# Retention q and k: rotated into a zero-padded tile and transposed by DMA, with a dense state product per head pair

## The edit

The rotation of a main chunk now writes q and k into a tile of 1024 columns per slot (`qkp`), zeroed once, in which each pair of heads appears twice: in the half r = 0 with only its first head filled in, in the half r = 1 with only its second. Stage R becomes one DMA transpose of this tile (eight blocks of 128) into `qkT`, and stands earlier in `order`; the TensorE transposes and the three copies from PSUM are gone. KV adds two products of 128 columns per pair into one 128x128 block, and one operation per pair decays the state and adds the block. The prefix keeps its own q and k tiles, now inside the PT tiles of the second slot. The causal multiply, the matmuls' number in scT and OR and all other stages are as before.

```diff
-    order=[..., ("tload", -3, -4), ("M", None, 2), ("store", None, 4), ("GF", 2, None),
-           ..., ("G", 1, None), ("R", None, 0), ("SC", None, 0),
+    order=[..., ("tload", -3, -4), ("R", None, 0), ("M", None, 2), ("store", None, 4), ("GF", 2, None),
+           ..., ("G", 1, None), ("SC", None, 0),
...
-    qk, b_qk = slots("qk", 4, [128, 512], BF16)
-    kT, b_kT = slots("kT", 2, [128, 2, 128], BF16)
-    qTp = [[sb(f"qTp{i}_{r}", [128, 2, 128], BF16) for r in range(2)] for i in range(2)]
+    qkp_all = sb("qkp", [128, 2 * 1024 + 128], BF16)
+    qkp = [qkp_all[:, i * 1024:(i + 1) * 1024] for i in range(2)]
+    qkT, b_qkT = slots("qkT", 2, [128, 8, 128], BF16)
...
+    qk_pre = [PT[1][i // 2][:, (i % 2) * 512:(i % 2 + 1) * 512] for i in range(4)]
...
+            q0 = (c % 2) * 1024
+            o5 = qkp_all[:, q0:q0 + 1152].rearrange("p (r x) -> p r x", r=2)[:, :, 0:512].rearrange(
+                "p r (a x) -> p a r x", a=4)
+            oo = [o5[:, :, :, t * 32:(t + 1) * 32] for t in range(2)]
...
     def st_R(c):
-        s2 = c % 2
-        bank, bb = alloc("A")
-        pb = bank.bitcast(BF16)
-        for j in range(4):
-            S.add("pe", lambda e, j=j: e.transpose(pb[:, j * 128:(j + 1) * 128], qk[c % 4][:, j * 128:(j + 1) * 128],
-                                                   ident_bf[:]),
-                  reads=[b_qk[c % 4], b_const], writes=[bb])
-        S.add(cp(kT[s2][:].rearrange("p a b -> p (a b)"), pb[:, 256:512]), reads=[bb], writes=[b_kT[s2]])
-        for r in range(2):
-            S.add(cp(qTp[s2][r][r * 64:(r + 1) * 64, :, :].rearrange("p a b -> p (a b)"),
-                     pb[r * 64:(r + 1) * 64, 0:256]),
-                  reads=[bb], writes=[b_qTp[s2]])
+        S.add("sp", lambda e: e.dma_start_transpose(out=qkT[c % 2][:], in_=qkp[c % 2]),
+              reads=[b_qk[c % 2]], writes=[b_qkT[c % 2]], dmaq=f"tq{c % 2}", cost={"sp": 1.25, "dma": 4.0})
...
     def st_KV(c):
...
-        for j in range(2):
-            S.add("pe", lambda e, j=j: e.matmul(bank[:, j * 256:(j + 1) * 256],
-                                                lhsT=qk[c % 4][:, 256 + j * 128:256 + (j + 1) * 128], rhs=rvv[:, j],
-                                                start=True, stop=True),
-                  reads=[b_qk[c % 4], b_rv[c % 3]], writes=[bb])
-        kv = bank.rearrange("p (j x) -> p j x", j=2)
-        S.add(tt(Sst[:].rearrange("p a b -> p (a b)"), Sst[:].rearrange("p a b -> p (a b)"), cdtab[:], ALU.mult),
-              reads=[b_S, b_constB], writes=[b_S])
-        for r in range(2):
-            S.add("dve", lambda e, r=r: e.tensor_tensor(out=Sst[r * 64:(r + 1) * 64, :, :],
-                                                        in0=Sst[r * 64:(r + 1) * 64, :, :],
-                                                        in1=kv[r * 64:(r + 1) * 64, :, r * 128:(r + 1) * 128],
-                                                        op=ALU.add),
-                  reads=[bb, b_S], writes=[b_S])
+            for r in range(2):
+                q = r * 2 + j
+                S.add("pe", lambda e, j=j, r=r, q=q: e.matmul(
+                    bank[:, j * 128:(j + 1) * 128], lhsT=qkp[c % 2][:, r * 512 + (2 + j) * 128:r * 512 + (3 + j) * 128],
+                    rhs=rv[c % 3][:, q * 128:(q + 1) * 128], start=(r == 0), stop=(r == 1)),
+                    reads=[b_qk[c % 2], b_rv[c % 3]], writes=[bb])
+        for j in range(2):
+            S.add("dve", lambda e, j=j: e.scalar_tensor_tensor(
+                out=Sst[:, j, :], in0=Sst[:, j, :], scalar=cdtab[:, j * 128:j * 128 + 1], in1=bank[:, j * 128:(j + 1) * 128],
+                op0=ALU.mult, op1=ALU.add), reads=[bb, b_S, b_constB], writes=[b_S])
```

More of the change, by code:

```diff
@@ L30 @@
     pools={"A": [0, 1, 2, 7], "B": [3, 4, 5, 6]},
-    order=[("T", None, -1), ("load", -9, -3), ("tload", -3, -4), ("M", None, 2), ("store", None, 4), ("GF", 2, None),
-           ("PV", None, 1), ("OR", None, 1), ("KV", None, 1), ("O", None, 3), ("G", 1, None), ("R", None, 0), ("SC", None, 0),
+    order=[("T", None, -1), ("load", -9, -3), ("tload", -3, -4), ("R", None, 0), ("M", None, 2), ("store", None, 4), ("GF", 2, None),
+           ("PV", None, 1), ("OR", None, 1), ("KV", None, 1), ("O", None, 3), ("G", 1, None), ("SC", None, 0),
            ("T", -2, None), ("P", -1, -1), ("scT", None, 0), ("P2", -1, -1),
@@ L428, in build_program @@
     rotw, b_rotw = slots("rotw", 1, [128, 512], F32)
-    qk, b_qk = slots("qk", 4, [128, 512], BF16)
-    kT, b_kT = slots("kT", 2, [128, 2, 128], BF16)
-    qTp = [[sb(f"qTp{i}_{r}", [128, 2, 128], BF16) for r in range(2)] for i in range(2)]
-    b_qTp = [Buf(f"qTp{i}") for i in range(2)]
+    qkp_all = sb("qkp", [128, 2 * 1024 + 128], BF16)
+    qkp = [qkp_all[:, i * 1024:(i + 1) * 1024] for i in range(2)]
+    b_qk = [Buf(f"qk{i}") for i in range(2)]
+    qkT, b_qkT = slots("qkT", 2, [128, 8, 128], BF16)
     rv, b_rv = slots("rv", 3, [128, 512], BF16)
@@ L440, in build_program @@
     b_PT = [[Buf(f"PT{i}_{u}") for u in range(2)] for i in range(2)]
+    qk_pre = [PT[1][i // 2][:, (i % 2) * 512:(i % 2 + 1) * 512] for i in range(4)]
+    b_qk_pre = [Buf(f"qkpre{i}") for i in range(4)]
     sqq, b_sqq = slots("sqq", 1, [128, 512], BF16)
@@ L488, in alloc_pair @@
         return ps_all[:, i * 512:(i + 2) * 512], [b_bank[i], b_bank[i + 1]]
-    qnames = ["pe", "act", "dve", "pool", "const", "constB", "cs0", "cs1", "dkt", "th0", "th1", "tm0", "tm1"]
+    qnames = ["pe", "act", "dve", "pool", "const", "constB", "cs0", "cs1", "dkt", "th0", "th1", "tm0", "tm1", "tq0", "tq1"]
     qnames += [f"ws{i}" for i in range(NST)]
@@ L556, in build_program @@
         memset_all(Vaug[i], 2.0, b_Vaug[i])
-    for i in range(2):
-        for r in range(2):
-            memset_all(qTp[i][r], 0.0, b_qTp[i])
+    S.add("pool", lambda e: e.memset(qkp_all[:], 0.0), writes=b_qk)
     for t, b in zip(xs + yy, b_xs + b_yy):
@@ L728, in ev_rot @@
         if nqk == 2:
-            t3, q3 = tbx(c), c % 4
+            t3, b_o = tbx(c), b_qk[c % 2]
         else:
-            t3 = q3 = (c // 2) % 4
+            t3 = (c // 2) % 4
+            b_o = b_qk_pre[t3]
         src = bank[:, 0:512].rearrange("p (g t i) -> p g t i", g=8, t=2)
@@ L738, in ev_rot @@
         w = rotw[0][:, 0:wd].rearrange("p (g t i) -> p g t i", g=ng, t=2)
-        o = qk[q3][:, w0:w0 + wd].rearrange("p (g t i) -> p g t i", g=ng, t=2)
+        if nqk == 2:
+            q0 = (c % 2) * 1024
+            o5 = qkp_all[:, q0:q0 + 1152].rearrange("p (r x) -> p r x", r=2)[:, :, 0:512].rearrange(
+                "p r (a x) -> p a r x", a=4)
+            oo = [o5[:, :, :, t * 32:(t + 1) * 32] for t in range(2)]
+            spl = lambda v: v.rearrange("p (a r) i -> p a r i", r=2)
+        else:
+            o5 = qk_pre[t3][:, 0:wd].rearrange("p (g t i) -> p g t i", g=ng, t=2)
+            oo = [o5[:, :, t, :] for t in range(2)]
+            spl = lambda v: v
         S.add("dve", lambda e: e.tensor_tensor(out=u, in0=src, in1=cC.unsqueeze(2).to_broadcast([128, ng, 2, 32]),
@@ L745, in ev_rot @@
               reads=[bb, b_tb[t3]], writes=[b_rotw[0]])
[L746 to L749, removed]
+        S.add(tt(oo[0], spl(u[:, :, 0, :]), spl(w[:, :, 1, :]), ALU.subtract),
+              reads=[b_rotu[0], b_rotw[0]], writes=[b_o])
+        S.add(tt(oo[1], spl(w[:, :, 0, :]), spl(u[:, :, 1, :]), ALU.add),
+              reads=[b_rotu[0], b_rotw[0]], writes=[b_o])
     def ev_rv(c, bank, bb, c0=0):
@@ L875, in st_SC @@
                                                                     bias=negC[s2][:, 0:1], scale=ATT_SCALE),
-                  reads=bb + [b_negC[s2]], writes=[b_PT[s2][blk]])
+                  reads=bb + [b_negC[s2]], writes=[b_PT[s2][blk]] + (b_qk_pre if c == NP + 1 else []))
             if first:
@@ L890, in st_scT @@
                 S.add("pe", lambda e, j=j, r=r, q=q: e.matmul(
-                    bank[:, q * 128:(q + 1) * 128], lhsT=kT[s2][:, j, :], rhs=qTp[s2][r][:, j, :], start=True, stop=True),
-                    reads=[b_kT[s2], b_qTp[s2]], writes=[bb])
+                    bank[:, q * 128:(q + 1) * 128], lhsT=qkT[s2][:, r * 4 + 2 + j, :], rhs=qkT[s2][:, r * 4 + j, :],
+                    start=True, stop=True), reads=[b_qkT[s2]], writes=[bb])
         S.add("dve", lambda e: e.tensor_tensor(out=scD[s2][:], in0=bank, in1=causal[:], op=ALU.mult),
@@ L926, in st_KV @@
         bank, bb = alloc("B")
-        rvv = rv[c % 3][:].rearrange("p (r j e) -> p j r e", r=2, j=2)
         for j in range(2):
-            S.add("pe", lambda e, j=j: e.matmul(bank[:, j * 256:(j + 1) * 256],
-                                                lhsT=qk[c % 4][:, 256 + j * 128:256 + (j + 1) * 128], rhs=rvv[:, j],
-                                                start=True, stop=True),
-                  reads=[b_qk[c % 4], b_rv[c % 3]], writes=[bb])
-        kv = bank.rearrange("p (j x) -> p j x", j=2)
```

(18 more changed lines are left out.)

## What the kernel has to compute

```python
q = rotate_pairs(q, cos, sin)
k = rotate_pairs(k, cos, sin) * (RET_QK_DIM ** -0.5)
...
# intra-chunk: (Q K^T * D) V
sc = jnp.einsum('bnchd,bnmhd->bnhcm', q, k) * decay_in[None, None]
o_inner = jnp.einsum('bnhcm,bnmhe->bnche', sc, v)
# per-chunk state contribution, decayed to the chunk end
kv_chunk = jnp.einsum('bnmhd,bnmhe,hm->bnhde', k, v, k_dec).astype(jnp.float32)

def step(state, kv):
    return state * chunk_decay[None, :, None, None] + kv, state
...
o_cross = jnp.einsum('bnchd,bnhde,hc->bnche', q, prev, q_dec)
o = (o_inner + o_cross).astype(jnp.float32).reshape(B, S, RET_HEADS, RET_V_DIM)
```

## Baseline

| what | value |
|---|---|
| time, median of 3 runs | 671.64 us |
| the profiled execution: time; span of its slowest core | 673.29 us; 671.7 us |
| TensorE (PE) busy | 607.1 us, 90% |
| VectorE (DVE) busy | 525.8 us, 78% |
| ScalarE (ACT) busy | 414.8 us, 62% |
| GpSimd (POOL) busy | 204.3 us, 30% |
| chain that ended last, share of PE | 78% |
| DMA queue, share of 16 engines | 50.4% |

### Profiler output for the unedited kernel

The page is one execution under the profiler, slowest core; times in us unless marked ns, Lnnn a source line. Parts: engine busy times, 40 slices in busy tenths (PEclk is TensorE's granted clock), DMA queues, the critical chain, the costliest instruction groups (busy, mean ns, idle before and its releaser), DMA issues.

```text
span 671.7 us, 19097 instructions; the slowest of 8 cores (661.8 to 671.7 us)
## 1 busy us (share of the span) xinstructions
PE 607.1 (90%) x5059; PEld 372.0 (55%) x5059; DVE 525.8 (78%) x1047; ACT 414.8 (62%) x732; POOL 204.3 (30%) x264
## 2 busy tenths in 40 slices
PE   0697869797899999999999999999999999999974
PEld 0464646555555555566555556566555655555541
DVE  0687877556678888888888888788888888888874
ACT  4776877564446756766666567666676675665532
POOL 2644432212212323322322322323333332332230
PEclk9997879798899999999999999999999999999978
DMA  7999997723324444535625446637356353414113
GB/s 191 337 311 337 325 307 226 248 64 80 80 64 111 110 113 126 131 77 133 135 65 159 111 99 124 128 95 131 101 130 147 101 132 101 112 49 111 49 48 110
DMA packets 89337, 94.14 MB, mean 140 GB/s; under 512 B 68624, under 2 KB 69008, under 8 KB 89232
## 3 DMA queue, kind: packets, MB, share of 16 engines
q1 hardware_dynamic: 89232, 92.93, 50.4%
HBM read 59.88 MB, written 16.78 MB: 114 GB/s over the span
## 4 chain that ended last, share of the span: by engine, by line
PE 78%; DMA 5%; issue 5%; DVE 5%; ACT 4%; POOL 2%; SPq 1%; DVEq 0%; POOLq 0%; ACTq 0%
PE ps L708 34%; PE ps L1018 16%; PE ps L714 11%; PE ps L871 4%; PE ps L948 2%; PE ps L904 2%; DMA dkt<-dk_pre 2%; DMA fg_rep_s<-fg_rep 2%; PE ps L701 1%; DMA wstage<-w_o 1%; PE ps L994 1%; PE ps L990 1%; ACT PT L874 1%; PE ps L929 1%; PE ps L849 1%
## 5 line engine op out<-in xcount | busy, mean ns | idle before, releaser
L708 PE MATMUL ps<-Wa,hT 128*128 128x512 bf16 (+2 forms) x1032 | 169.5, 319 | 2.2 <-DVE hT L512 2.2
L708 PEld LDWEIGHTS ps<-Wa,hT 128*128 128x128 bf16 x1032 | 89.8, 100 | 59.9 <-issue 2.6
L708 PE MATMUL ps<-Wb,hT 128*128 128x512 bf16 x512 | 115.7, 379 | 1.9 <-ACT sqk L771 1.9
L1018 PE MATMUL ps<-Wo,mixT 128*128 128x512 bf16 x512 | 116.0, 380 | 0.0
L880 POOL TENSOR_SCALAR_AFFINE_SELECT PT<-PT 128x1024 bf16<-128x1024 bf16 x63 | 81.2, 1301 | 52.3 <-ACT PT L874 52.3
L1001 POOL TENSOR_TENSOR gns<-gns,neghalf 128x4 f32<-128x4 f32 x32 | 33.0, 1031 | 174.8 <-DVE gns L999 174.7
L1018 PEld LDWEIGHTS ps<-Wo,mixT 128*128 128x128 bf16 x512 | 50.3, 98 | 54.6 <-issue 1.0
L708 PEld LDWEIGHTS ps<-Wb,hT 128*128 128x128 bf16 x512 | 48.5, 98 | 56.1 <-issue 2.9
L874 ACT ACTIVATE PT<-ps,negC 128x1024 bf16<-128x1024 f32 x64 | 71.1, 1113 | 4.3 <-DVE negC L782 3.8
L680 ACT ACTIVATE junk<-xs 128x1025 bf16<-128x1025 f32 x64 | 67.5, 1055 | 2.7 <-DMA xs<-x_all 1.3
L714 PEld LDWEIGHTS ps<-hT,Wb 128*128 128x128 bf16 x1024 | 63.9, 102 | 5.7 <-issue 2.5
(11 more groups left out here) (126 smaller groups left out, 1009.3 us busy)
## 6 DMA issues: line engine op xcount, KB each, us to landing
xs<-x_all SPq DMA_DIRECT2D x64, 512.0 KB, 8.3
out<-yy SPq DMA_DIRECT2D x32, 512.0 KB, 3.1
wstage<-w_r SPq DMA_DIRECT2D x16, 640.0 KB, 11.5
tb<-tabs SPq DMA_DIRECT2D x32, 256.0 KB, 4.6
wstage<-w_o SPq DMA_DIRECT2D x8, 512.0 KB, 7.1
wstage<-w_k SPq DMA_DIRECT2D x2, 512.0 KB, 6.6
gate<-cs_pre SPq DMA_DIRECT2D x2, 512.0 KB, 13.0
fg_rep_s<-fg_rep SPq DMA_DIRECT2D x1, 512.0 KB, 11.5
```

What stands on the lines that cost most here:

```text
L708: S.add("pe", lambda e, kb=kb: e.matmul(bank[:, c0:c0 + n], lhsT=hT[c % 2][:, kb * 128:(kb + 1) * 128], rhs=W[:, kb, w0:w0 + n], start=(kb ...
L1018: S.add("pe", lambda e, kb=kb, bank=bank, half=half: e.matmul(bank[:, 0:512], lhsT=mixT[s2][:, kb * 128:(kb + 1) * 128], rhs=Wo[:, kb, hal ...
```

## On the chip

Change in run time: -0.93%.

The changed kernel takes 665.13 us (median of 5 runs) against 671.64 us before: a ratio of 0.9907, 95% interval 0.9887 to 0.9927.

A forecast was written before the change was run, and what follows sets the result against it. TensorE, busy 99.73 of 100 us, was taken to set the main part's pace. Taking 7.4 us of transposes off 671.6 us, with nothing for KV, copies, update or DMA, gave 664.2 us; predicted 664.5 us, range 657 to 675.

The forecast's parts named there:

- The main term: Main part, TensorE's stream: removing the four transposes saves 0.23 us a chunk, 7.4 us in 32 chunks.
- KV gains nothing on TensorE: KV products, main part: two of 256 columns take 0.22 us; four of 128 are as many columns, so no gain.
- They buy slack, not time: Main part: three PSUM copies and the shorter state update leave ScalarE and VectorE, which don't set the pace; no time gained.
- The sum: Whole kernel: 671.6 us less 7.4 us for the transposes, with no wait expected, gives 664.2 us.
- The DMA transpose that replaces them adds no wait: Each main chunk: 13.0 us available for an issue and a landing of about 3.4 us, so no wait expected.
- the 0.65 of my estimate: Main part: DMA share of 0.54 holds two transposes per chunk; a third should take it to about 0.65.
- The forecast way to lose: Scheduler books 4.0 us per DMA transpose, misorders VectorE and ScalarE; end 691 us; chance 0.11 for slower by over 2%.

## Afterwards

### Why the prediction was right in time and main cause, and what it mis-sized

The forecast was 664.5 us. The main cause of the measured outcome, 665.13 after 671.64 us, is the one that was forecast: TensorE sets the pace of the main part, and its stream lost four transposes a chunk, 0.22 us of a turn of 15.78 us.

- **The main term, 0.23 us for the transposes of a chunk, 7.4 us in 32: right.** A turn runs from the retention's score products of one chunk to those of the next, and the main part has 31. The steady turn, the most frequent length, went from 15.78 to 15.56 us, on every core. With four idle transposes put back on TensorE, and all else of the change kept, it went back to 15.78 us and the time to 673.17 us, 1.2% above the changed kernel and a little above the kernel before. TensorE ran at its full granted clock in the kernel before, the changed one and this one (1.00 over 400 to 500 us, its level of 2.4 GHz). The Trainium skill, "TensorE: Matmul & The Clock Gate", section "Wait — 56ns, not 53.3ns?", gives 55.6 ns from start to start for products of 128 columns on the warm clock; the trace agrees with 0.22 us for four.
- **KV gains nothing on TensorE: right.** Two products of 256 columns took 0.22 us, four of 128 columns 0.22 us.
- **"They buy slack, not time", said of the missing copies and the shorter state update: this step failed for the update.** TensorE was busy for 99.73 of 100 us in the stretch that was read, and I took the rest for nothing. But a few turns were longer than the steady one, by 4.7 us in the 26 turns between the first two and the last three, because TensorE needed a PSUM bank that ScalarE or VectorE still read: seven times, 1.9 us idle in all, for ScalarE's square of k, which itself waited for VectorE's copy out of the same bank, and for 0.5 us for VectorE's state update. With the fused update these turns are longer by 1.8 us. The old update put back alone brought the changed kernel to 668.19 us, 3.1 us more at the same steady turn: 2.4 us more in the 26 turns, and 2.5 us more in the first two, where the score products wait 1.5 us for the old update. The new update alone brought the old kernel to 670.67 us, 0.3% faster, with the 4.7 us down to 2.0. So the term set to zero is worth some 2.5 us in the 26 turns. How much of it each wait carries, through the order of VectorE and ScalarE, was not settled. The missing copies seem worth little there: the changed kernel with the old update lacks them too, and keeps 4.2 of the 4.7 us, at the shorter steady turn.
- **The sum still came out, in part by luck, because a loss hid that term.** Over the eight cores the mean span fell by 7.9 us in the profiled executions: 5.7 us by the steady turn (26 x 0.22), 2.9 us by the waits in the 26 turns, 3.2 us in the start and the first two turns, where cores of one kernel differ by as much (the 1.5 us wait for the old update is part of it), against 3.9 us lost in the last three turns. There the scores' exponential comes late. First the changed kernel, then the one before; rows are start, duration, engine and line, with the idle time in brackets and what ended it:

```profile
619.57 0.38 PE L768 MATMUL ps<-sqq,ones_bf 128*128 128x512 bf16 x1
620.77 0.27 DVE L792 TENSOR_SCALAR negC<-tmpc,cst,negsinkmax 128x1 f32<-128x1 f32 x1
621.14 2.12 ACT L874 ACTIVATE PT<-ps,negC 128x1024 bf16<-128x1024 f32 x2 [0.72 <-DVE negC L792]
622.40 0.38 PE L890 MATMUL ps<-qkT 128*128 128x128 bf16 x4 [2.46 <-ACT PT L874]
```

```profile
633.19 0.38 PE L758 MATMUL ps<-sqq,ones_bf 128*128 128x512 bf16 x1
634.03 0.38 PE L890 MATMUL ps<-qTp,kT 128*128 128x128 bf16 x4 [0.46 <-ACT PT L874]
```

  VectorE computes the softmax shift (negC) behind the rotation here, ScalarE's exponential waits for it, and scT waits 2.46 us where it waited 0.46. That is 2.0 of the 3.9 us; two waits of 0.7 and 1.1 us behind the same chain of the shift are most of the rest. The order of VectorE's operations is the scheduler's. The new state update goes with it: the old kernel with the new update alone has such a wait of 2.4 us in this row (waiting engine and line, what it waited for, us, times, longest) and loses 1.4 us in its last three turns, and the changed kernel with the old update has none and wins back 1.8. So the update gives up at the end part of what it gains before; by which steps the scheduler comes to this order was not settled.

```profile
PE ps L890 <- ACT PT L874: 2.4, 1, 2.4
```

- **The DMA transpose that replaces them adds no wait: right for the steady turns.** In the turn that was read its result landed about 3.1 us after the issue and 8.8 us before its use, and a second such transpose per chunk left the 26 turns at 406.2 us against 406.4; that kernel as a whole took 668.34 us, and whether its longer first two turns come from the DMA stays open. The DMA share over 400 to 500 us was 0.55 on the slowest core, not the 0.65 of my estimate. A rise of about 0.1 was right: over 150 to 600 us the cores went from between 0.41 and 0.45 to between 0.51 and 0.57. But the 0.54 that I started from was the highest of the eight cores before, which showed 0.46 to 0.54. The Trainium skill, "VectorE: DVE Perf Modes", section "The three transpose paths", lists 390 ns for a 128x128 bf16 transpose on TensorE and 1309 ns by DMA. By durations alone that speaks against this change; here the TensorE ones showed 219 ns each and took 0.055 us of the engine that sets the pace, the DMA's 3.1 us for eight blocks lay in slack, and the measurement decides.
- **The forecast way to lose, a scheduler that books the DMA as full: refuted as the cause of the loss at the end.** The steady turns show no such loss. With no DMA time booked for the new transpose the last three turns took 49.1 instead of 49.3 us and the kernel 664.39 us, inside the changed kernel's interval.

### What to carry to other kernels

Where one engine fills the main part, price a change by what it takes off that engine's stream, from start to start, times the turns; a slower path on an idle engine costs nothing while its result lands well before its use. Then compare the turns with the steady turn: the few that are longer show which other engine still holds the bottleneck (here VectorE, directly or through ScalarE, with PSUM banks that are read late), and work taken off that engine can shorten them. Look at the last turns by themselves, since an order that serves the steady pipeline can lose there what the middle gained.

### What the runs showed of the hardware

Products with stationary tiles of 64 columns did not load their tiles ahead behind full tiles: the load began 0.14 us after the last full product had started, where a load of full tiles began at once, and the steady turn grew by 0.12 us. Zero-padding to full tiles, with 0.22 us of products against 0.23, avoided it. A third and a fourth DMA transpose of 128x1024 per turn, on the queue that also carries loads and stores, raised the DMA share over 400 to 500 us to 0.64 on the slowest core with no cost in the steady turns. A PSUM bank that ScalarE or VectorE read late showed as a few longer turns (4.7 us in 26) of a TensorE that was busy for 99.73 of 100 us.
